# Gathering an expert's tokens with the eight sample rows contracted as eight partitions instead of a zero-padded 128

## The chip, the cores and the metric

The kernel runs on one core of one Trainium2 chip. The metric is the device time of one launch in microseconds (us). The time before is 1201.73 us, the median of three runs (1200.85 to 1202.31).

## The reference

One inference step of a two-layer decoder trunk over a prompt of 256 tokens and a sample group of 8 tokens, 264 tokens in all, with a model width of 1024. Each layer computes, cut to what matters here:

```python
n = rms_norm(h, norm_mix[i]);  z = n @ w_in[i]            # seven sections of 1024 columns
# branch A: causal conv -> gated linear recurrence -> * gelu -> @ w_a_out
# branch B: gate -> causal conv -> gate -> @ w_b_out
h = h + (sigmoid(m_a) * out_a + sigmoid(m_b) * out_b) @ w_o[i]
n2 = rms_norm(h, norm_ffn[i])
h = h + (swiglu(n2, ...) if i % 2 == 0 else moe_swiglu(n2, ...))
h = h + sigmoid(rms_norm(h, norm_ple[i]) @ w_ple_gate[i]) * (p[i] @ w_ple_proj[i])
```

and the mixture of experts of layer 1, which the change is in:

```python
logits = x @ router                       # 8 experts, float32
top_v, top_i = top_k(logits, 2);  top_w = softmax(top_v)
comb = einsum(top_w, one_hot(top_i))      # weight of each token for each expert
for e in range(8):
    out = out + comb[..., e:e+1] * swiglu(x, w_gu[e], w_dn[e])   # w_gu 1024x3072, w_dn 1536x1024
```

All weights come in float32 from device memory.

## The kernel before

Tokens stand in the free dimension (264 columns), the width on the 128 partitions in 8 chunks. A float32 weight unit of 128x2048 elements (1 MB) is loaded by SyncE, split by ScalarE into a float16 high part and by VectorE into a float16 low part, and TensorE makes three products per weight chunk (high by high, high by low, low by high). In the dense stages these have 264 columns (L556 to L558). Weight units rotate through four slots, so TensorE's unit n frees the slot for unit n+4.

In the mixture-of-experts stage each expert works only on its own tokens, packed into CAP = 96 slots. What is done for expert e:

- `one_hot` (VectorE, L1702) writes `sel[e % 2]`, three blocks of 128 tokens by 96 slots, with a one where a token has a slot. Block t = 2 is meant for the 8 sample tokens; its other 120 rows are zero since `pos` was filled with -1 there.
- `gather(e, g)` (TensorE, L783) for g = 0 to 3 picks the expert's columns of the normalized activations: for two width chunks and for the high and the low part it accumulates three products of `nt` (tokens on the partitions, 128 width columns) by `sel` (96 columns). `nt[:, :, 2, :]` holds the 8 sample tokens in its first 8 partitions. For g = 3 the routing weights `prs` are gathered in the same way, with `sel` as the stationary side and 2 columns.
- `by_token(e)` (TensorE, L800) transposes `sel` into 96 slots by tokens, three transposes of 128 columns, for the later scatter.
- ScalarE copies each filled bank out (`gathered`, L1185, and `by_token`, L1193).
- `gate_up` (L848 to L850, twelve units of 48 products with 96 columns), `down` (L863, six units of float32 products with 512 columns) and `scatter` (L809, L810) then compute the expert.

All is written out in program order for each engine. TensorE does the gathers of expert e + 2 between the units of expert e + 1: `gather` 0 and 1, `down`, `gather` 2 and 3, two `gate_up` units, `by_token`. For expert 0 the gathers stand ahead of everything else of the stage, and for expert 1 there is no `down` between the halves yet. A gather waits for its bank of two to be copied out, and the first `gate_up` unit of an expert for the last copies. SyncE's queue loads 18 MB per expert and waits for free slots.

Since `nt` lies over memory that held other data, GpSimd clears `nt[:, :, 2, :]` at L476 once the recurrence branch of layer 1 is done with it (`ga_ready`), and ScalarE waits for that (`nt_clear`, L1135) before it writes the rows of the tokens there.

The functions that are changed:

Of the kernel before, what the change touches and what calls it, by code (L numbers as in the profile page):

```python
# [7 lines left out]
F16 = mybir.dt.float16  # L8
# [4 lines left out]
P = 128  # L13
SEQ, NSAMP, D, LAYERS = 256, 8, 1024, 2
# [18 lines left out]
CAP = 96  # L33
SPILLS = -(-T // CAP) - 1
TOK = ((0, P), (P, P), (SEQ, NSAMP))
# [56 lines left out]
def program(nc, a, o):  # L92

    ctx = ExitStack()
    with ctx:
        def sb(name, shape, dt=F32):
            return ctx.enter_context(nc.sbuf_tensor(name, shape, dt))

        def sem(name):
            return ctx.enter_context(nc.semaphore(name))  # L100
# [40 lines left out]
        prs = sb("prs", [P, 3, NE + 1, 2], F16)  # L141
# [9 lines left out]
        identh = sb("identh", [P, P], F16)  # L151
# [25 lines left out]
        nt = w1_half[:, 0:6 * D].rearrange("p (s t n) -> p s t n", s=2, t=3)  # L177
        at = 3 * D
# [11 lines left out]
        at = 4 * C * CAP  # L190
        sel = [ga_flat[:, at + i * 3 * CAP:at + (i + 1) * 3 * CAP].rearrange("p (t n) -> p t n", t=3) for i in range(2)]
# [41 lines left out]
        ga_ready, gb_ready, xm_ready = sem("ga_ready"), sem("gb_ready"), sem("xm_ready")  # L233
        st_ready, rows_out = sem("st_ready"), sem("rows_out")
        hid_ready = sem("hid_ready")
        mask_ready, pos_ready = sem("mask_ready"), sem("pos_ready")
        sel_ready, nt_clear = sem("sel_ready"), sem("nt_clear")
        sc_full, sc_done = sem("sc_full"), sem("sc_done")
        csl_ready = sem("csl_ready")
        ys_ready = sem("ys_ready")  # L240
# [18 lines left out]
        at = AX_H  # L259
        for l in range(LAYERS):  # L260
# [4 lines left out]
            at = AX_NORM[-1]  # L265
# [8 lines left out]
            at = AX_PLE[-1]  # L274
# [144 lines left out]
        def _(pool):  # L419
# [52 lines left out]
                    pool.wait_ge(const_ready, N_CONST + 1)  # L472
                    side_gates(l + 1)

            pool.wait_ge(ga_ready, 4 * LAYERS)
            nc.gpsimd.memset(nt[:, :, 2, :], 0.0).then_inc(nt_clear, 1)  # L476
            pool.wait_ge(aux_done, AX_POS)
            spilled = pool.value_load(flag[0:1, 0:1], min_val=0, max_val=1)
            gu = a["moe_w_gu"][0].rearrange("e (c p) (g j m) -> p e g j c m", p=P, g=2, j=EC)
# [1 line left out]
            with pool.If(spilled > 0):  # L481
                with pool.Fori(0, SPILLS) as p:
                    with pool.Fori(0, NE) as e:
# [6 lines left out]
                        with pool.Fori(0, C) as j:  # L490
                            pool.wait_ge(sp_used, (p * NE + e) * (EC + C) + (j + (EC + 1)))
                            src = dn[:, bass.ds(e, 1), bass.ds(j, 1), :, :]
                            for g in range(2):
                                c = EC // 2
# [10 lines left out]
        def _(pe):  # L505
            ax = [0]

            def aux_bank():

                i = ax[0]  # L510
                ax[0] += 1
                if i >= 4:
                    pe.wait_ge(aux_done, i - 3)
                return aux[:, i % 4, :]
# [161 lines left out]
            for k in range(3):  # L676
                for u in range(SEC):
                    at = {2 * i: [(hid_ready, 4 * k + i + 1)] for i in range(4)} if u == 0 else None
# [6 lines left out]
            bank = aux_bank()  # L685
            for c in range(C):
                if c % 2 == 0:
                    pe.wait_ge(nf_ready, 4 * 4 + c // 2 + 1)
                last = nc.tensor.matmul(bank[0:NE, 0:T], rt[:, c, :], nf[:, c, :], start=(c == 0), stop=(c == C - 1))
            last.then_inc(aux_full, 1)  # L690
            bank = aux_bank()
            pe.wait_ge(aux_done, AX_LGT)
            for t, (lo, n) in enumerate(TOK):
                last = nc.tensor.transpose(bank[0:n, t * NE:(t + 1) * NE], lgt[:, lo:lo + n], ident[0:NE, 0:NE])
# [14 lines left out]
            bank = aux_bank()  # L709
            for t, (lo, n) in enumerate(TOK):  # L710
                last = nc.tensor.transpose(bank[0:NE, lo:lo + n], rank[0:n, t, :], ident[0:n, 0:n])
# [3 lines left out]
            bank = aux_bank()  # L715
            for t, (lo, n) in enumerate(TOK):
                nc.tensor.transpose(bank[0:n, t * NE:(t + 1) * NE], cum[:, lo:lo + n], ident[0:NE, 0:NE])
            nc.tensor.matmul(bank[0:1, 3 * NE:3 * NE + 1], over[:], ones[0:NE, 0:1], start=True,
                             stop=True).then_inc(aux_full, 1)
# [10 lines left out]
            with pe.If(spilled > 0):  # L730

                with pe.Fori(0, SPILLS) as p:
                    with pe.Fori(0, NE) as e:
# [3 lines left out]
                        for c in range(C):  # L737
                            bank = aux[:, c // 4, (c % 4) * CAP:(c % 4 + 1) * CAP]
                            for i in range(6):
                                t, n = i // 2, TOK[i // 2][1]  # L740
                                nc.tensor.matmul(bank, nt[0:n, i % 2, t, c * P:(c + 1) * P], sel[0][0:n, t, :],
                                                 start=(i == 0), stop=(i == 5))
                        for t, (_, n) in enumerate(TOK):
                            last = nc.tensor.matmul(aux[0:CAP, 2, 0:2], sel[0][0:n, t, :], prs_e[0:n, t, :],
                                                    start=(t == 0), stop=(t == 2))
                        slots_by_token(aux[:, 3, :], sel[0]).then_inc(sp_gat, 1)
                        with pe.Fori(0, EC) as j:
# [3 lines left out]
                            for g in range(2):  # L751
                                for k in range(C):
                                    w = ow[:, g * 1024 + k * P:g * 1024 + (k + 1) * P]
                                    last = nc.tensor.matmul(acc[:, g, 0:CAP], w, xg_f[:, k, :], start=(k == 0),
                                                            stop=(k == C - 1))
                            last.then_inc(sp_used, 1)
                        with pe.Fori(0, C) as j:
                            pe.wait_ge(sp_hid, (q + 1) * EC + 1)
                            pe.wait_ge(sp_w, (q * (EC + C) + j) * 32 + (EC + 1) * 32)
                            for k in range(EC):  # L760
                                last = nc.tensor.matmul(acc[0:CAP, 2, 0:P], hid_f[:, k, :], ow[:, k * P:(k + 1) * P],
                                                        start=(k == 0), stop=(k == EC - 1))
# [4 lines left out]
                                             stop=True).then_inc(sp_sc, 1)  # L767
# [6 lines left out]
            def fill_bank(key):  # L774

                k = FILL[key]
                assert k == fills[0]
                fills[0] += 1
                if k >= 2:
                    pe.wait_ge(fill_done[k % 2], k // 2)  # L780
                return aux[:, k % 2, :], fill_full[k % 2]

            def gather(e, g):  # L783

                bank, full = fill_bank(("g", e, g))
                if g == 0:
                    pe.wait_ge(sel_ready, e + 1)
                for c in (2 * g, 2 * g + 1):
                    for s in range(2):
                        at = (c % 2 * 2 + s) * CAP  # L790
                        for t in range(3):
                            last = nc.tensor.matmul(bank[:, at:at + CAP], nt[:, s, t, c * P:(c + 1) * P],  # L792
                                                    sel[e % 2][:, t, :], start=(t == 0), stop=(t == 2))
                if g == 3:
                    for t in range(3):
                        last = nc.tensor.matmul(bank[0:CAP, 4 * CAP:4 * CAP + 2], sel[e % 2][:, t, :],
                                                prs[:, t, e, :], start=(t == 0), stop=(t == 2))
                last.then_inc(full, 1)

            def by_token(e):  # L800
                bank, full = fill_bank(("t", e, 0))
                for t in range(3):
                    last = nc.tensor.transpose(bank.bitcast(F16)[0:CAP, t * P:(t + 1) * P], sel[e % 2][:, t, :], identh[:])
                last.then_inc(full, 1)

            def scatter_into(bank, e, c):
                pe.wait_ge(ys_ready, 2 * e + c // 4 + 1)
# [62 lines left out]
            for g in range(4):  # L870
                gather(0, g)
            by_token(0)
            for e in range(-1, NE):
                for g in range(DN_U):
                    if e + 1 < NE:
                        gate_up((e + 1) * GU_U + 2 * g)
                        gate_up((e + 1) * GU_U + 2 * g + 1)
                    if e >= 1 and g < 2:
                        scatter(e - 1, (4 * g, 4 * g + 1))
                    if e + 2 < NE and g == 2:  # L880
                        gather(e + 2, 0)
                        gather(e + 2, 1)
                    if e + 2 < NE and g == 3:
                        by_token(e + 2)
                    if e >= 0:
                        down(e * DN_U + g)
                    if e >= 1 and g < 2:
                        scatter(e - 1, (4 * g + 2, 4 * g + 3))
                    if e + 2 < NE and g == 2:
                        gather(e + 2, 2)  # L890
                        gather(e + 2, 3)
# [14 lines left out]
            for g in range(2):  # L906
                pe.wait_ge(nf_ready, 4 * 6 + 2 * g + 2)
                for t, (lo, n) in enumerate(TOK):
                    bank = aux_bank()
                    for c in range(4):  # L910
                        last = nc.tensor.transpose(bank[0:n, c * P:(c + 1) * P], nf[:, 4 * g + c, lo:lo + n], ident[:])
# [4 lines left out]
        def _(act):  # L916
            ax, ots, prs = [0], [0], [0]

            def aux_bank():
                i = ax[0]  # L920
                ax[0] += 1
                act.wait_ge(aux_full, i + 1)
                return aux[:, i % 4, :]
# [191 lines left out]
            for k in range(3):  # L1115
                for u in range(SEC):
                    n = N_DN + SEC * k + u
# [8 lines left out]
            bank = aux_bank()  # L1126
# [3 lines left out]
            def rows_of_tokens(s):  # L1130
                for t, (_, n) in enumerate(TOK):
                    nc.scalar.activation(nt[0:n, s, t, :], aux_bank().bitcast(F16)[0:n, :],
                                         ACT.Copy).then_inc(aux_done, 1)

            act.wait_ge(nt_clear, 1)  # L1135
            rows_of_tokens(0)
            nc.scalar.activation(mask_t, aux_bank()[0:NE, 0:T], ACT.Copy).then_inc(aux_done, 1)
            from_vector()
# [1 line left out]
            bank = aux_bank()  # L1140
            for t, (_, n) in enumerate(TOK):
                nc.scalar.activation(pos[0:n, t, 0:NE], bank[0:n, t * NE:(t + 1) * NE], ACT.Copy)
# [723 lines left out]
```

## Time and profile before

| | us |
|---|---|
| median of 3 runs | 1201.73 (1200.85 to 1202.31) |
| the profiled execution | 1200.85 |
| its span, first to last instruction | 1199.2 |
| TensorE busy | 1168.0 (97%) |
| VectorE busy | 870.7 (73%) |
| ScalarE busy | 628.7 (52%) |
| GpSimd busy | 26.7 (2%) |
| mean granted TensorE clock | 0.993 |

A matmul record of TensorE runs from its start to its modelled end and overlaps the next one's; what a product costs in a row of products is therefore the distance between two starts, and not the duration of its record. The weight loads ("PEld") have records of their own. Shapes of TensorE's rows read as partitions contracted * columns of the stationary side, then the moving side.

### The profile page before, as it was taken

What the parts mean: (1) busy time and instruction counts of PE and PEld (TensorE: products, weight loads), DVE (VectorE), ACT (ScalarE), POOL (GpSimd) and SP (SyncE); (2) the same over time, 40 slices, a digit from 0 to 9 for tenths busy, and PEclk for the clock granted to TensorE, in tenths of its full rate; (3) what the DMA queues carried; (4) which work ended last, traced back from release to release, by engine and by line L of the source; (5) the groups of instructions that cost most, each with busy time, mean ns of one, the idle gap of its engine ahead of it and who ended that gap; (6) DMA issues with size and microseconds to landing.
All of it is one profiled execution on the core that took longest, in us unless ns stands there. A gap on an engine that the chain in (4) does not pass through costs nothing.

```text
span 1199.2 us, 27341 instructions
## 1 busy us (share of the span) xinstructions
PE 1168.0 (97%) x11977; PEld 933.3 (78%) x11977; DVE 870.7 (73%) x962; ACT 628.7 (52%) x613; POOL 26.7 (2%) x60
## 2 busy tenths in 40 slices
PE   7999999999999999899999997999999999999998
PEld 4888888878888888688888884877777777777456
DVE  5986886877666568994988676777676676767465
ACT  4555744455555446447564436765555555654232
POOL 4000001000000001000001000000000000000000
PEclk8999999999999999999999998999999999999999
DMA  9665665636656554365575555999999999999501
GB/s 268 215 210 178 200 210 190 195 121 211 209 183 202 195 193 147 117 204 184 177 228 193 183 204 188 395 397 408 385 382 377 398 378 377 397 376 330 206 1 37
DMA packets 171067, 289.31 MB, mean 241 GB/s; under 512 B 5195, under 2 KB 132187, under 8 KB 170954
## 3 DMA queue, kind: packets, MB, share of 16 engines
q1 hardware_dynamic: 169242, 283.71, 66.8%
q0 software_dynamic: 1728, 4.16, 1.2%
q8 instruction: 78, 1.28, 0.4%
q14 instruction: 19, 0.16, 0.0%
HBM read 286.53 MB, written 1.52 MB: 240 GB/s over the span
## 4 chain that ended last, share of the span: by engine, by line
PE 89%; DVE 8%; ACT 2%; issue 1%; DMA 0%; ACTq 0%; SPq 0%; DVEq 0%
PE acc L556 16%; PE acc L558 16%; PE acc L557 16%; PE aux L863 14%; PE acc L848 6%; PE acc L850 5%; PE acc L849 5%; PE acc L541 2%; PE acc L548 2%; PE acc L542 2%; PE aux L792 1%; DVE wl L1265 1%; DVE xb L1345 1%; PE aux L645 1%; DVE sa L1293 1%; DVE rstd L1326 1%
## 5 line engine op out<-in xcount | busy, mean ns | idle before, releaser
L556 PE MATMUL acc<-xn,wh 128*128 128x264 f16 x1424 | 393.0, 276 | 2.2 <-DVE wl L1265 2.2
L558 PE MATMUL acc<-xn,wl 128*128 128x264 f16 x1424 | 393.0, 276 | 0.0
L557 PE MATMUL acc<-xn,wh 128*128 128x264 f16 x1424 | 393.0, 276 | 0.0
L1265 DVE SCALAR_TENSOR_TENSOR wl<-raw,wh 128x2048 f16<-128x2048 f32 x124 | 283.5, 2289 | 104.9 <-ACT wh L935 104.3
L935 ACT ACTIVATE wh<-raw 128x2048 f16<-128x2048 f32 x124 | 235.6, 1903 | 0.1
L848 PE MATMUL acc<-ga,wh 128*128 128x96 f16 x1536 | 199.8, 206 | 1.7 <-issue 1.1
L849 PE MATMUL acc<-ga,wh 128*128 128x96 f16 x1536 | 199.7, 206 | 0.0
L850 PE MATMUL acc<-ga,wl 128*128 128x96 f16 x1536 | 199.7, 206 | 0.0
L1271 DVE SCALAR_TENSOR_TENSOR wl<-raw,wh 128x2048 f16<-128x2048 f32 x64 | 144.3, 2287 | 60.6 <-ACT wh L944 60.6
L944 ACT ACTIVATE wh<-raw 128x2048 f16<-128x2048 f32 x64 | 122.1, 1910 | 101.0 <-PE acc L850 97.3
L556 PEld LDWEIGHTS acc<-xn,wh 128*128 128x128 f16 x1424 | 139.3, 98 | 23.4 <-ACT wh L935 2.5
L849 PEld LDWEIGHTS acc<-ga,wh 128*128 128x128 f16 x1536 | 150.4, 98 | 8.5 <-issue 8.3
L848 PEld LDWEIGHTS acc<-ga,wh 128*128 128x128 f16 x1536 | 150.5, 98 | 7.8 <-issue 7.6
L557 PEld LDWEIGHTS acc<-xn,wh 128*128 128x128 f16 x1424 | 139.3, 98 | 21.1
L558 PEld LDWEIGHTS acc<-xn,wl 128*128 128x128 f16 x1424 | 139.3, 98 | 20.9
L850 PEld LDWEIGHTS acc<-ga,wl 128*128 128x128 f16 x1536 | 150.4, 98 | 0.0
L979 ACT ACTIVATE ot<-acc 128x528 f32<-128x528 f32 x47 | 28.6, 609 | 124.3 <-PE acc L558 97.3
L1271 DVE SCALAR_TENSOR_TENSOR wl<-sa,wh 128x2048 f16<-128x2048 f32 x16 | 36.7, 2292 | 32.7 <-ACT wh L944 32.7
L944 ACT ACTIVATE wh<-sa 128x2048 f16<-128x2048 f32 x16 | 30.6, 1911 | 25.8 <-PE acc L850 25.7
L556 PE MATMUL acc<-w,wh 128*128 128x264 f16 x144 | 39.7, 276 | 0.0
L557 PE MATMUL acc<-w,wh 128*128 128x264 f16 x144 | 39.7, 276 | 0.0
L558 PE MATMUL acc<-w,wl 128*128 128x264 f16 x144 | 39.7, 276 | 0.0
(279 smaller groups left out, 1647.8 us busy)
## 6 DMA issues: line engine op xcount, KB each, us to landing
raw<-in_moe_w_gu SPq DMA_DIRECT2D x64, 1024.0 KB, 10.3
raw<-in_w_in SPq DMA_DIRECT2D x56, 1024.0 KB, 5.1
raw<-in_ffn_w_gu SPq DMA_DIRECT2D x24, 1024.0 KB, 5.2
sa<-in_moe_w_gu SPq DMA_DIRECT2D x16, 1024.0 KB, 9.2
xb<-in_moe_w_gu SPq DMA_DIRECT2D x16, 1024.0 KB, 10.7
raw<-in_ffn_w_dn SPq DMA_DIRECT2D x12, 1024.0 KB, 5.2
ya<-in_moe_w_dn SPq DMA_DIRECT2D x10, 1024.0 KB, 7.9
sg<-in_moe_w_dn SPq DMA_DIRECT2D x10, 1024.0 KB, 7.4
```

Source lines behind the costliest of these rows:

```text
L556: nc.tensor.matmul(bank, hi, x[:, 0, x0 + k, :], start=(k == 0), stop=False)
L557: nc.tensor.matmul(bank, hi, x[:, 1, x0 + k, :], start=False, stop=False)
L558: last = nc.tensor.matmul(bank, lo, x[:, 0, x0 + k, :], start=False, stop=(k == k_chunks - 1))
L848: nc.tensor.matmul(bank, hi, x[:, 0, k, :], start=first, stop=False)
L849: nc.tensor.matmul(bank, hi, x[:, 1, k, :], start=False, stop=False)
L850: last = nc.tensor.matmul(bank, lo, x[:, 0, k, :], start=False, stop=end)
L863: last = nc.tensor.matmul(aux[0:CAP, 2 + half, :], hid_e[:, 2 * g + k, :], w[:, k, half * 512:(half + 1) * 512], start=(2 * g + k == 0), s ...
L935: nc.scalar.activation(wh[:, s, 0:size], raw_slot[s][:, 0:size], ACT.Copy, scale=WS).then_inc(hi_done, 1)
L944: nc.scalar.activation(wh[:, j % SLOTS, :], g_slot[j % G_SLOTS], ACT.Copy, scale=WS).then_inc(g_hi, 1)
L979: nc.scalar.activation(dst, psum_ready(n), func, scale=scale).then_inc(evac_done, 1)
L1265: op(V.scalar_tensor_tensor(out=wl[:, s, 0:size], in0=raw_slot[s][:, 0:size], scalar=WS, in1=wh[:, s, 0:size], op0=ALU.mult, op1=ALU.subtr ...
L1271: op(V.scalar_tensor_tensor(out=wl[:, j % SLOTS, :], in0=g_slot[j % G_SLOTS], scalar=WS, in1=wh[:, j % SLOTS, :], op0=ALU.mult, op1=ALU.su ...
```

## The change

The third product of each accumulation, the one of the sample tokens, takes 8 partitions of both operands instead of 128. The same holds for the routing weights. `by_token` calls the helper that the spill path already has (`slots_by_token`), whose third transpose reads 8 partitions and writes 8 columns instead of 128. With that the other 120 rows of the third block are read no longer, and GpSimd's memset, its wait and ScalarE's wait for it go.

```diff
-            pool.wait_ge(ga_ready, 4 * LAYERS)
-            nc.gpsimd.memset(nt[:, :, 2, :], 0.0).then_inc(nt_clear, 1)
             pool.wait_ge(aux_done, AX_POS)
...
                         at = (c % 2 * 2 + s) * CAP
-                        for t in range(3):
-                            last = nc.tensor.matmul(bank[:, at:at + CAP], nt[:, s, t, c * P:(c + 1) * P],
-                                                    sel[e % 2][:, t, :], start=(t == 0), stop=(t == 2))
+                        for t, (_, n) in enumerate(TOK):
+                            last = nc.tensor.matmul(bank[:, at:at + CAP], nt[0:n, s, t, c * P:(c + 1) * P],
+                                                    sel[e % 2][0:n, t, :], start=(t == 0), stop=(t == 2))
                 if g == 3:
-                    for t in range(3):
-                        last = nc.tensor.matmul(bank[0:CAP, 4 * CAP:4 * CAP + 2], sel[e % 2][:, t, :],
-                                                prs[:, t, e, :], start=(t == 0), stop=(t == 2))
+                    for t, (_, n) in enumerate(TOK):
+                        last = nc.tensor.matmul(bank[0:CAP, 4 * CAP:4 * CAP + 2], sel[e % 2][0:n, t, :],
+                                                prs[0:n, t, e, :], start=(t == 0), stop=(t == 2))
                 last.then_inc(full, 1)
 
             def by_token(e):
                 bank, full = fill_bank(("t", e, 0))
-                for t in range(3):
-                    last = nc.tensor.transpose(bank.bitcast(F16)[0:CAP, t * P:(t + 1) * P], sel[e % 2][:, t, :], identh[:])
-                last.then_inc(full, 1)
+                slots_by_token(bank, sel[e % 2]).then_inc(full, 1)
...
-            act.wait_ge(nt_clear, 1)
             rows_of_tokens(0)
```

The helper, unchanged, with `TOK = ((0, 128), (128, 128), (256, 8))`:

```python
def slots_by_token(bank, one_hot):
    for t, (lo, n) in enumerate(TOK):
        last = nc.tensor.transpose(bank.bitcast(F16)[0:CAP, lo:lo + n], one_hot[0:n, t, :], identh[0:n, 0:n])
    return last
```

TensorE's row at the start of the expert stage, before: expert 0's gathers (L792, L796), its `by_token` (L803) and the first products of `gate_up`. Names are the tiles written and read; the sizes are those of the output, so the number of partitions contracted isn't in them.

```order
L769 UNCONDITIONAL_BRANCH
L792 MATMUL aux<-ga,w 128x96 x48
L796 MATMUL aux<-prs,ga 96x2 x3
L803 MATMUL aux<-identh,ga 96x128 x3
L848 MATMUL acc<-ga,wh 128x96
L849 MATMUL acc<-ga,wh 128x96
L850 MATMUL acc<-ga,wl 128x96
```

The same place now:

```order
L767 UNCONDITIONAL_BRANCH
L790 MATMUL aux<-ga,w 128x96 x48
L794 MATMUL aux<-prs,ga 96x2 x3
L724 MATMUL aux<-identh,ga 96x128 x2
L724 MATMUL aux<-identh,ga 96x8
L844 MATMUL acc<-ga,wh 128x96
L845 MATMUL acc<-ga,wh 128x96
L846 MATMUL acc<-ga,wl 128x96
```

Nothing moved: the third transpose writes 8 columns, and every third of the 48 and the last of the 3 contract 8 partitions. It is the same for the other experts, except that their 48 stand in two rows of 24.

GpSimd's row behind the last row outputs of layer 1, before:

```order
L468 DMA out_lru_h_prompt<-rows 16x1x64
L468 DMA out_lru_h_sample<-rows 8x1024
L476 MEMSET w 128x2x1024
L478 TENSOR_LOAD flag
L478 ISA x2
```

and now:

```order
L468 DMA out_lru_h_prompt<-rows 16x1x64
L468 DMA out_lru_h_sample<-rows 8x1024
L476 TENSOR_LOAD flag
L476 ISA x2
L479 COMPARE_AND_BRANCH
```

The memset of `nt` (which lies in the tile `w1`, here `w`) is gone, and the read of the spill flag follows the last output directly.

## Rows read from the trace of the kernel before

**Rows 1.** The page: span, TensorE's busy time, shares of the chain that ended last.

```profile
span 1199.2 us, 27341 instructions
...
PE 1168.0 (97%) x11977; PEld 933.3 (78%) x11977; DVE 870.7 (73%) x962; ACT 628.7 (52%) x613; POOL 26.7 (2%) x60
...
PE 89%; DVE 8%; ACT 2%; issue 1%; DMA 0%; ACTq 0%; SPq 0%; DVEq 0%
```

**Rows 2.** Stretches: length, busy time and count by engine, granted clock, DMA.

```profile
744.00:749.00 5.00, 4.58 (x54) 4.37 (x54) 2.43 (x2) 2.74 (x7) 0.00 (x0) 0.50 0.19 35
749.00:750.00 1.00, 0.96 (x15) 0.99 (x16) 0.01 (x1) 0.11 (x1) 0.00 (x0) 0.60 1.00 406
...
1149.00:1152.50 3.50, 3.50 (x11) 1.40 (x12) 3.36 (x7) 0.00 (x0) 0.00 (x0) 0.52 0.00 0
...
800.00:1060.00 260.00, 260.00 (x3639) 188.76 (x3638) 180.88 (x166) 144.01 (x125) 0.00 (x0) 1.00 1.00 388
```

**Rows 3.** The group of L792: count, busy time, mean ns, idle time before.

```profile
L792 PE MATMUL aux<-ga,w 128*128 128x96 f16 x384 | 20.6, 215 | 4.6 <-issue 3.2 <-ACT ga L1185 1.4
```

**Rows 4.** TensorE in time, 6 to 12.5 us: start, duration, instruction; full clock.

```profile
7.53 0.14 PEld L604 LDWEIGHTS aux<-ident,w 128*128 128x128 f32 x1
...
7.58 0.14 PEld L605 LDWEIGHTS aux<-ident,w 128*128 128x128 f32 x1
7.69 0.27 PE L605 MATMUL aux<-ident,w 128*128 128x128 f32 x1
7.89 0.13 PEld L606 LDWEIGHTS aux<-ident,w 8*128 8x128 f32 x1 [0.17 <-issue]
...
8.05 0.14 PEld L604 LDWEIGHTS aux<-ident,w 128*128 128x128 f32 x1
```

**Rows 5.** The same view a little later, at the lower clock.

```profile
10.38 0.47 PE L604 MATMUL aux<-ident,w 128*128 128x128 f32 x1
...
10.65 0.42 PE L605 MATMUL aux<-ident,w 128*128 128x128 f32 x1
...
11.00 0.27 PE L606 MATMUL aux<-ident,w 8*128 8x8 f32 x1
11.20 0.18 PEld L604 LDWEIGHTS aux<-ident,w 128*128 128x128 f32 x1
```

**Rows 6.** All engines in time, 733.3 to 733.8 us.

```profile
732.92 1.02 ACT L1132 ACTIVATE w<-aux 128x1024 f16<-128x1024 f16 x1 [0.38 <-PE aux L702]
733.21 0.61 PE L702 MATMUL aux<-identh,xn 128*8 128x128 f16 x8
...
733.74 0.11 PEld L583 LDWEIGHTS acc<-identh 128*128 128x128 f16 x2
```

**Rows 7.** TensorE in time from 831.1 us, where 96 partitions follow 128.

```profile
831.14 0.21 PE L850 MATMUL acc<-ga,wl 128*128 128x96 f16 x1
831.18 0.28 PE L809 MATMUL aux<-gb 96*128 96x264 f16 x1
```

**Rows 8.** Expert 1's two halves of gathers in time.

```profile
763.29 1.18 PE L792 MATMUL aux<-ga,w 128*128 128x96 f16 x24
765.89 1.19 PE L792 MATMUL aux<-ga,w 128*128 128x96 f16 x24 [1.42 <-ACT ga L1185]
```

**Rows 9.** Pieces of the chain that ended last: start, length, what.

```profile
744.06 4.02 PE aux L792 x48
...
798.80 1.02 PE aux L792 x24
799.82 3.48 PE aux L863 x8
```

**Rows 10.** GpSimd in time, 600 to 760 us: the memset.

```profile
658.71 1.82 POOL L476 MEMSET w<- 128x2048 f16 x1
```

**Rows 11.** VectorE in time: one operation before and beside the memset.

```profile
650.88 2.29 DVE L1265 SCALAR_TENSOR_TENSOR wl<-raw,wh 128x2048 f16<-128x2048 f32 x1 [2.49 <-ACT wh L935]
...
657.23 2.29 DVE L1265 SCALAR_TENSOR_TENSOR wl<-raw,wh 128x2048 f16<-128x2048 f32 x1 [1.53 <-ACT wh L935]
```

More of the change, by code:

```diff
@@ L236, in program @@
         mask_ready, pos_ready = sem("mask_ready"), sem("pos_ready")
-        sel_ready, nt_clear = sem("sel_ready"), sem("nt_clear")
+        sel_ready = sem("sel_ready")
         sc_full, sc_done = sem("sc_full"), sem("sc_done")
```

## The prediction

> **What bounds the kernel.** I read the head of the page first: TensorE is busy for 97% of the span, and the chain that ended last lies on it for 89% [rows 1]. Since the change is in the expert stage, the next view is the busy time by stretch: from 800 to 1060 us TensorE is busy for 260.00 of 260.00 us at full clock, VectorE for 181 and ScalarE for 144 [rows 2]. The DMA share there is 1.00 too, at 388 GB/s, so I looked whether TensorE waits for a transfer. It does not: it has no idle time in the stretch, and 406 GB/s was moved a little earlier. So in this stage every nanosecond that TensorE gains or loses in a gather is one of the kernel, as long as TensorE doesn't speed up by more than 406/388, or 4.6%.
>
> Then what a gather costs. L792 has 384 records with 206 ns or more each, but they overlap [rows 3]. In the chain, 24 of them take 1.02 us and `down` follows at once (798.80 + 1.02 = 799.82) [rows 9]: 42.5 ns for a product of 96 columns at 2.4 GHz. For expert 0 it is 4.02 us for 48, or 84 ns [rows 9], as the granted clock there is 0.50, the level of 1.2 GHz [rows 2]. All products of L792 together are some 8 x 48 x 42.5 ns, about 18 us with expert 0's share, 1.5% of the kernel. No view so far shows what 8 partitions instead of 128 would change. The last view does: TensorE in order of time, where the trace already has 8-partition instructions between full ones, with the weight loads beside them.
>
> **What a change of the partition count costs.** In the opening transposes L604 and L605 contract 128 partitions and L606 contracts 8. Between two full ones the next weight load starts while the first still streams: L604's at 7.53, L605's at 7.58, and L605's product at 7.69 [rows 4]. At L606 this overlap is gone. Its load starts only at 7.89, 0.20 us after L605's product. The streaming of 128 float32 columns is 0.11 us of that (7.58 to 7.69, from the end of L604's load to the next product), and 0.09 us is a stall. The way back has it again: from L606's load at 7.89 to L604's at 8.05 are 0.16 us, of which the load takes about 0.055 (7.53 to 7.58) and 8 columns almost nothing, so 0.09 to 0.10 is stall. In float16 the width of the output shows the same price: the eight transposes with 8 columns of weights at 733.21 take 0.61 us as records, their starts are 0.056 us apart (0.61 less one record of 0.22, by 7), the last starts at 733.60, is through at 733.65, and the next full load starts at 733.74, again 0.09 us later [rows 6]. It isn't any odd shape that does this: 96 partitions after 128 follow in 0.04 us, the normal distance [rows 7].
>
> At the lower clock L604 to L605 is 0.27 us with 0.06 of exposed load, so 0.21 of streaming. L605 to L606 is 0.35, a stall of 0.14, and L606 to the next load is 0.20, again 0.14 after load and columns [rows 5].
>
> I read this as the array running empty before its partition setting changes, in both directions. The page "TensorEngine Tiling (Array Packing)" of the Trainium skill, section Key Properties, says that changing the tiling mode, and not only the tile, drains TensorE. By that rule the trace agrees with its 0.09 us. The page "TensorE: Matmul & The Clock Gate", in its table of goals, holds that one product over 32 partitions takes as long as one over 128; by this rule alone the gathers would cost what they do now.
>
> **The sum, part by part.**
>
> *Gather products.* Every accumulation of three has one change to 8 partitions and one back. At full clock that is 2 x 0.093 us, and after each the weight load, hidden so far, is exposed; for float16 that is about 0.01 us (a row of 24 from rest takes 1.19 us against 1.18 [rows 8]). The eight-partition product itself stays at 96 columns, 42.5 ns. So +0.206 us for an accumulation that takes 0.128 now. An expert has 16 of them: +3.30 us. Bounds: 0 (no drain for true products, since the rows above are transposes), 1.6 (one direction only), 4.5 (16 x 2 x 0.14, the stall of [rows 5] at either clock). I take 3.30, since the float32 and the float16 rows give the same stall.
>
> *Routing weights* (three products of 2 columns, 96 wide as weights, whose load I estimate from the float32 row at 0.04 us): 2 x 0.093 + 0.04 + 0.04 + 0.01, about +0.28. *The transposes of `by_token`*: 2 x 0.093, loads of 0.05, less 0.05 since 120 of 128 columns go: +0.19. Both bounded by 0 (−0.05 for the transposes) and about 0.4.
>
> Together +3.77 us for an expert at full clock, and +26.4 for experts 1 to 7. Of the first half of expert 1's gathers part is hidden: behind it TensorE now idles 1.42 us until ScalarE has copied a bank out [rows 8], and that copy doesn't wait for the added time. This takes off 1.4: +25.0.
>
> *Expert 0*, at 1.2 GHz [rows 2]: 16 x (2 x 0.14 + 0.02) = 4.8, routing weights 0.4, transposes 0.2: +5.4. TensorE has nothing else to do there, and `gate_up` waits for the gathers, so all of it counts.
>
> *The clock.* It was 0.50 while expert 0's gathers ran and full again at 750 [rows 2], soon after `gate_up` began. With thinner work ahead of it, I expect the return to come later, with `gate_up` running a few us at half speed, each of which loses half: between 0 and 3 us, I take 1.2. Expert 1's 48 products stand in one row with only the wait between them, now some 5 us of thin work, and the clock may fall behind them as it did at 1149, where it stayed at 0.52 for 3.5 us [rows 2], a loss of about 1.7. I take 1.0 for it, bounds 0 and 3.4.
>
> *The memset* is 1.82 us on GpSimd at 658.7 [rows 10]. ScalarE's first copy behind it starts at 732.92 [rows 6], 72 us after it ended, so its wait never held anything. Beside the memset VectorE's operation takes 2.29 us, as it does without it [rows 11]. GpSimd's next work is a read of a flag much later. Cost and gain: 0, and with the cover gone 0 still, as no one stands behind it.
>
> *What slower gathers trigger.* ScalarE copies a bank when it is full, so its weight copies behind `gathered` start up to 1.6 us later; it has 116 us idle in 260 and is up to four units ahead. DMA gets slack. 0.
>
> Sum: 25.0 + 5.4 + 1.2 + 1.0 = 32.6 us. The profiled execution took 1200.85, which gives 1233.5; it lies 0.9 below the median of the runs shown, so the forecast is 1234 us, 2.7% slower.
>
> **Rivals.**
>
> 1. *The clock falls in every expert.* Each expert then has a stretch of half speed after its gathers: 1.7 us lost for a stretch like that at 1149 [rows 2], six more experts, +10: 1244, and with stretches twice as long 1254. For it: thin bursts of 24 products grow from 1.02 to 2.7 us. Against: each has dense work ahead of and behind it, 3.48 us of `down` between the halves [rows 9]. 12%.
>
> 2. *Half the stall*: one direction only, or part hidden under the neighbours. Some 16 of the 32 us: 1217. For it: the float16 rows of the trace show only one way back. Against: [rows 4] has both. 6%.
>
> 3. *No stall for true products.* All the rows with a stall are transposes with an identity. Then only 120 columns per expert go, 8 x 0.05: 1201.3, no change. This would also be the time if the changed kernel kept its third product on the full array. Against: the rows tell a change of shape from none and not one kind of content from another. 4%.
>
> 4. *The short product runs beside its neighbour*, the case on the other side: if an 8-partition product can overlap the next full one, its 42.5 ns vanish, 8 x 17 x 0.0425 = 5.8 us less: 1196. It decides for faster from the point at which a change costs under 20 ns instead of 93. For it speaks that 8 partitions need little of the array. Against: L606 overlaps with nothing on either side [rows 4]. 3%. The clock gate page, section on the mechanism of packing, has weight loads pass a running product where the row groups differ; here the groups of the full product include those of the short one, and no run yet shows which holds.
>
> **How the numbers follow.** My forecast has 75%; its own range, from the bounds of the stall and the clock, is 1224 to 1242. To hold the time 8 times in 10 the range takes in most of rival 1 and not rivals 2 to 4: 1221 to 1249. A run can tell about 0.2%, or 2.4 us, from no change. Faster by more: rival 4, 3%. Within: rival 3, 4%. Slower: 93%.
>
> **What the profile will show.** If I am right: the 24 products of a half take about 2.7 us (8 x 0.334) instead of 1.02; the load of the third product of each accumulation starts some 0.13 us after the second product, and not before that has streamed; an idle "issue" stands at TensorE's loads; expert 0's gathers take about 9 us at 0.50; an expert's cycle is about 3.8 us longer than now; DMA share falls below 1.00. Wrong: halves of 1.0 us (rival 3) or 0.7 (rival 4), a clock under 1.00 in 800 to 1060 (rival 1), or TensorE idle behind ScalarE there.

## The result

The changed kernel takes 1236.62 us (median of four timed runs, 1234.82 to 1239.66) against 1202.02 before, a ratio of 1.0291 (95% interval 1.0266 to 1.0317): 2.9% slower. The profiled execution took 1241.73 us, with a span of 1240.1; the single runs lie 7 us apart, those before 3, and that spread turned out to be part of the answer.

### The profile page after: what moved, and what is told of

It reads as the page before. It is cut to its first block, busy times and chain, and to the rows that moved or that the text cites. A ratio compares the mean times of both kernels' runs of the same rounds, so it can differ in the third digit from the quotient of the medians.

```text
span 1240.1 us, 27339 instructions
## 1 busy us (share of the span) xinstructions
PE 1211.8 (98%) x11977; PEld 957.4 (77%) x11977; DVE 871.0 (70%) x962; ACT 629.4 (51%) x613; POOL 24.9 (2%) x59
## 4 chain that ended last, share of the span: by engine, by line
PE 89%; DVE 7%; ACT 2%; issue 1%; DMA 0%; ACTq 0%; SPq 0%; DVEq 0%
PE acc L554 15%; PE acc L556 15%; PE acc L555 15%; PE aux L859 14%; PE acc L844 6%; PE acc L846 5%; PE acc L845 5%; PE aux L790 3%; PE acc L539 2%; PE acc L546 2%; PE acc L540 2%; DVE wl L1260 1%; DVE xb L1340 1%; PE aux L643 1%; DVE rstd L1321 1%; PE aux L594 1%
## 5 line engine op out<-in xcount | busy, mean ns | idle before, releaser
L844 PE MATMUL acc<-ga,wh 128*128 128x96 f16 x1536 | 212.2, 212 | 0.2 <-issue 0.2
L845 PE MATMUL acc<-ga,wh 128*128 128x96 f16 x1536 | 212.0, 212 | 0.0
L846 PE MATMUL acc<-ga,wl 128*128 128x96 f16 x1536 | 212.0, 212 | 0.0
L845 PEld LDWEIGHTS acc<-ga,wh 128*128 128x128 f16 x1536 | 155.6, 101 | 7.8 <-issue 7.6
L844 PEld LDWEIGHTS acc<-ga,wh 128*128 128x128 f16 x1536 | 155.5, 101 | 6.7 <-issue 6.4
L846 PEld LDWEIGHTS acc<-ga,wl 128*128 128x128 f16 x1536 | 155.6, 101 | 0.0
L790 PE MATMUL aux<-ga,w 128*128 128x96 f16 (+1 forms) x384 | 46.1, 219 | 3.3 <-issue 3.2
L790 PEld LDWEIGHTS aux<-ga,w 128*128 128x128 f16 (+1 forms) x384 | 27.2, 96 | 25.0 <-issue 6.9
L554 PE MATMUL acc<-w,wh 128*128 128x264 f16 x144 | 39.7, 276 | 0.0
```

What stands on the lines that cost most here:

```text
L554: nc.tensor.matmul(bank, hi, x[:, 0, x0 + k, :], start=(k == 0), stop=False)
L790: last = nc.tensor.matmul(bank[:, at:at + CAP], nt[0:n, s, t, c * P:(c + 1) * P], sel[e % 2][0:n, t, :], start=(t == 0), stop=(t == 2))
L844: nc.tensor.matmul(bank, hi, x[:, 0, k, :], start=first, stop=False)
L845: nc.tensor.matmul(bank, hi, x[:, 1, k, :], start=False, stop=False)
L846: last = nc.tensor.matmul(bank, lo, x[:, 0, k, :], start=False, stop=end)
```

## The profile after

The head of the page, to be held against [rows 1]: busy time by engine, the granted clock in 40 slices, the DMA share, and the shares of the chain that ended last.

```profile
span 1240.1 us, 27339 instructions
...
PE 1211.8 (98%) x11977; PEld 957.4 (77%) x11977; DVE 871.0 (70%) x962; ACT 629.4 (51%) x613; POOL 24.9 (2%) x59
...
PEclk7999999999999999999999997999999999999999
DMA  9665665646555654465666647899898897988601
...
PE 89%; DVE 7%; ACT 2%; issue 1%; DMA 0%; ACTq 0%; SPq 0%; DVEq 0%
```

VectorE and ScalarE do what they did, to within 0.7 us. The count of matmul records is the same. All the time went onto TensorE, whose busy time grew by 44 us, so the added time is covered by its records and doesn't show as idle time. GpSimd lost its memset, 1.8 us (experiment 1 puts it back).

The pieces of the chain that ended last, as [rows 9]:

```profile
745.34 7.31 PE aux L790 x48
...
809.21 2.57 PE aux L790 x24
811.78 3.60 PE aux L859 x8
...
862.34 2.57 PE aux L790 x24
...
917.07 2.57 PE aux L790 x24
```

A half of 24 products takes 2.57 us instead of 1.02, and the `down` behind it 3.60 instead of 3.48, since the last change back stands at its start. Expert 0's 48 products take 7.31 instead of 4.02. From one expert's first half to the next (a cycle, in what follows) it was 49.38 us each time, as in this stretch of the trace before:

```profile
798.80:848.18 49.38, 49.38 (x699) 35.98 (x696) 34.57 (x32) 27.39 (x23) 0.00 (x0) 1.00 1.02 406
```

Now it is 53.13 (809.21 to 862.34) or 54.73 (862.34 to 917.07). The two values are 1.60 apart, so the loss has two parts.

The first part is in TensorE's weight loads in order of time. These are five consecutive loads of one half: two full ones, one of eight partitions, and two full ones again.

```profile
811.04 0.11 PEld L790 LDWEIGHTS aux<-ga,w 128*128 128x128 f16 x2
...
811.23 0.09 PEld L790 LDWEIGHTS aux<-ga,w 8*128 8x128 f16 x1
...
811.38 0.11 PEld L790 LDWEIGHTS aux<-ga,w 128*128 128x128 f16 x2
```

The two full loads follow each other at once (x2 in 0.11 us). The eight-partition load starts 0.19 us after the first of them, and the next full load 0.15 us after it; the accumulation thus takes 0.34 us (811.38 less 811.04), where it took 0.128 (1.02 us for eight). There are 128 such accumulations in the groups of L790, next to [rows 3]; the first row is `gate_up`, in which TensorE now idles for 0.2 us in all, where the page before had 1.7:

```profile
L844 PE MATMUL acc<-ga,wh 128*128 128x96 f16 x1536 | 212.2, 212 | 0.2 <-issue 0.2
...
L790 PE MATMUL aux<-ga,w 128*128 128x96 f16 x256 | 34.5, 219 | 3.3 <-issue 3.2
L790 PE MATMUL aux<-ga,w 8*128 8x96 f16 x128 | 27.9, 218 | 0.0
```

The mean duration of a record hides the loss: 219 and 218 ns against 215. The distances show it.

The second part is in the granted clock. Stretches as in [rows 2] (length, busy time and count of TensorE, its loads, VectorE, ScalarE and GpSimd, clock, DMA share, GB/s): the start of expert 0's `gate_up`, the stretch behind the second half of expert 1's gathers, most of the cycles together, one cycle with a slow stretch, and that stretch itself.

```profile
754.00:758.00 4.00, 4.00 (x53) 4.00 (x52) 0.00 (x0) 0.08 (x2) 0.00 (x0) 0.50 1.02 414
...
773.00:779.75 6.75, 6.75 (x75) 5.87 (x74) 1.86 (x2) 1.59 (x4) 0.00 (x0) 0.50 0.96 353
...
800.00:1080.00 280.00, 280.00 (x3588) 199.72 (x3586) 180.03 (x165) 142.36 (x120) 0.00 (x0) 0.98 0.92 354
...
862.34:917.07 54.73, 54.73 (x696) 39.11 (x694) 34.66 (x33) 27.49 (x23) 0.00 (x0) 0.97 0.90 349
...
871.97:875.37 3.40, 3.40 (x48) 3.40 (x45) 0.15 (x1) 0.45 (x2) 0.00 (x0) 0.50 1.01 408
```

Before, the clock was 1.00 from 800 to 1060 [rows 2]. Now it drops to the level of 1.2 GHz from 872 to 875.4, right behind the second half of the gathers, and again with the same length at 926.6, 981.2, 1035.8 and 1090.4: five times in six experts. In such a stretch `gate_up` runs at half speed and 1.6 us is lost. In 754 to 758, where expert 0's `gate_up` begins, the clock is 0.50 as well, and it stays there until 759.3; before it was back at 750. It falls behind expert 1 too, from 773.0 to 779.8, in the second half of the gathers (3.18 us long) and in the `gate_up` behind it. Before, it was 1.00 there:

```profile
760.00:800.00 40.00, 37.98 (x735) 33.21 (x732) 35.22 (x27) 30.18 (x26) 0.00 (x0) 1.00 1.00 389
```

The DMA share from 800 us on fell to 0.92: the transfers now wait for TensorE.

Added up from the starts of the gathers in both traces, which differ by 1.3 us at expert 0 already, behind stages in which nothing is changed: from expert 0's first gather to expert 2's +9.1 us (54.7 became 63.9), six cycles of +3.75 make +22.5, five falls of 1.6 make +8.0, and behind the last expert nothing. With the 1.3 this is 40.9, the difference of the spans. Where the 1.3 us come from stays open. The clock of the opening was low for 13.6 us in place of 6.8, but the profiles of experiments 2 and 6 begin expert 0's gathers 1.6 and 0.8 us late as well, with less low clock in the opening than the kernel before.

## Experiments

### 1. The memset put back

```diff
+            pool.wait_ge(ga_ready, 4 * LAYERS)
+            nc.gpsimd.memset(nt[:, :, 2, :], 0.0).then_inc(nt_clear, 1)
             pool.wait_ge(aux_done, AX_POS)
...
+            act.wait_ge(nt_clear, 1)
             rows_of_tokens(0)
```

> The changed kernel with GpSimd's memset of the third block and the two waits for it put back; the contractions over 8 partitions stay. My theory (the memset was hidden on both sides, all of the loss is in TensorE's gathers): the time of the changed kernel, 1234 to 1242 us, halves of 24 products in 2.6 to 2.7 us, and the same clock falls behind the gathers, in as many experts as chance gives it, so single runs several us apart. Rival (taking away the memset cost something, by what GpSimd or ScalarE does earlier): 2 us or more away from that on the fast side.

Measured: 1238.28 us (1234.61 to 1238.42), ratio to the kernel before 1.0294 (1.0277 to 1.0311), the same as the changed kernel's within its interval. The two kinds of cycle are there again, in the stretches of this run:

```profile
807.32:860.44 53.12, 53.12 (x696) 37.50 (x694) 34.56 (x32) 27.50 (x23) 0.00 (x0) 1.00 0.98 372
860.44:915.17 54.73, 54.73 (x697) 39.11 (x694) 34.56 (x32) 27.50 (x23) 0.00 (x0) 0.97 0.91 352
```

This execution had three falls from 800 us on and not five. The memset is worth nothing that these runs can tell, and the number of falls differs from one execution to the next with the same products in the same order.

### 2. The short products grouped

```diff
-                for c in (2 * g, 2 * g + 1):
-                    for s in range(2):
-                        at = (c % 2 * 2 + s) * CAP
-                        for t in range(3):
-                            last = nc.tensor.matmul(bank[:, at:at + CAP], nt[:, s, t, c * P:(c + 1) * P],
-                                                    sel[e % 2][:, t, :], start=(t == 0), stop=(t == 2))
+                for ts in ((0, 1), (2,)):
+                    for c in (2 * g, 2 * g + 1):
+                        for s in range(2):
+                            at = (c % 2 * 2 + s) * CAP
+                            for t in ts:
+                                n = TOK[t][1]
+                                last = nc.tensor.matmul(bank[:, at:at + CAP], nt[0:n, s, t, c * P:(c + 1) * P],
+                                                        sel[e % 2][0:n, t, :], start=(t == 0 and at == 0),
+                                                        stop=(t == 2 and at == 3 * CAP))
```

> The kernel before, with the 16 third products over 8 partitions per expert, but the four of a bank stand together behind its eight full ones; routing weights and by_token stay on 128 partitions, the memset stays. 4 changes there and back per expert instead of 16, with the same number of short products. Theory (each change of the partition count empties the array, 0.207 us there and back): 4 x 0.207 = 0.83 us per expert, 5.8 for seven, 1.2 for expert 0 at the lower clock, 0.4 hidden behind expert 1's first half: 1208.6 us. A half of 24 products takes 1.43 us. Rival (an 8-partition product is slow by itself, some 0.14 us in any order): 16 x 0.1 x 2 per expert as in the changed kernel, about 1228 us or more, halves of 2.6 us.

The start and stop marks of the accumulations move to the first and the last product of the bank.

Measured: 1210.69 us (1210.15 to 1210.73), ratio 1.0073 (1.0056 to 1.0089). The chain and one cycle:

```profile
803.37 1.33 PE aux L794 x24
808.31 1.33 PE aux L794 x24
```
```profile
803.37:853.62 50.25, 50.25 (x699) 36.23 (x696) 34.57 (x32) 27.39 (x23) 0.00 (x0) 1.00 1.02 405
```

With the same number of short products and a quarter of the changes, a cycle grows by 0.87 us (50.25 less 49.38) where 0.83 was expected and the changed kernel has 3.75. A half takes 1.33 us, nearer to the 1.43 of the theory than to the rival's 2.6. The short product is not slow by itself; the change of the partition count is. The total came out 2 us above the expectation. In the profile 1.6 us of it stand ahead of expert 0's gathers, where nothing is changed, and from there to expert 2 it is 3.0 us more than before where 1.6 was expected: the clock was low for 10.2 us around expert 0 instead of 6.8, and it fell for 3.4 us behind expert 1.

### 3 and 4. The third product over 96 and over 64 partitions

The kernel before, with `for t, n in enumerate((P, P, 96))` or `64` in place of `for t in range(3)` in `gather`, the operands cut to `[0:n]`, and `by_token` as it was.

> The kernel before with the third products of gather and of the routing weights over 96 of the 128 partitions; by_token and the memset stay. Theory (what costs is a change of the array's setting, and 96 partitions use the setting of 128, as the scatter's rows do): 1202 us, halves of 1.02 us. Rival (any product with fewer partitions than its neighbour costs): up to the changed kernel's 1235 us.

> The same with 64 partitions in the third product. Theory (64 rows is a setting of its own): as slow as 8 partitions less the transposes' share, 1231 to 1239 us, halves of 2.6 us. Rival a (only a quarter of the array is a setting of its own, 64 rows run as 128): 1202 us. Rival b (the cost follows the rows left out): halfway, about 1218 us.

Measured: 96 partitions 1202.33 us, ratio 1.0006 (0.9996 to 1.0016); 64 partitions 1234.96 us, ratio 1.0276 (1.0257 to 1.0294). The first half and the cycle of the one:

```profile
799.08 1.05 PE aux L792 x24
```
```profile
799.08:848.52 49.44, 49.44 (x698) 36.04 (x696) 34.56 (x32) 27.39 (x23) 0.00 (x0) 1.00 1.02 407
```

and of the other:

```profile
809.26 2.59 PE aux L792 x24
```
```profile
809.26:862.20 52.94, 52.94 (x696) 37.42 (x694) 34.56 (x33) 27.50 (x23) 0.00 (x0) 1.00 0.98 376
```

The cost is a step. 96 rows cost 0.06 us in a cycle, 64 rows cost 3.56, and that is as much as 8 rows without the transposes' share. It follows neither the rows left out nor the mere fact of a shorter operand. The profile of the 64-partition kernel has no fall from 800 us on, though its halves last as long as those of the changed kernel. The edge lies between 96 and 64 partitions; no run here looked in between. The Trainium skill ("TensorEngine Tiling (Array Packing)", Available Configurations) lists row tilings of 128, 64 and 32 rows. The three sizes tried fit that list if 96 partitions count with 128 and 8 with 32.

### 5. The transposes alone

The kernel before with `by_token` calling `slots_by_token`.

> The kernel before with one edit of the change alone: by_token calls the helper, so its third transpose contracts 8 partitions and writes 8 columns; gathers and memset as before. Theory: one change there and back in each by_token, 0.19 us less the 120 columns, which my sum has in it already: from the start of the first transpose to what follows the third 0.34 us instead of 0.17, so +0.17 us for an expert and +1.3 to 1.6 us in all, 1203.3 us, hardly told from no change by the clock on the wall, but by the trace. Rival (the columns saved are what counts): 1201.5 us, third transpose 0.055 us after the second.

Measured: 1203.77 us (1203.28 to 1204.54), ratio 1.0018 (1.0009 to 1.0027). The cycle:

```profile
800.47:850.06 49.59, 49.59 (x698) 36.10 (x696) 34.56 (x32) 27.39 (x23) 0.00 (x0) 1.00 1.02 404
```

It grew by 0.21 us, against the 0.17 expected here and the 0.19 of the prediction. Eight times 120 columns saved lose to eight changes there and back. This edit alone makes the kernel slower, by 0.2%, with an interval just clear of no change; the cycle is the firmer reading, since part of the difference between the two profiles stands ahead of the expert stage.

### 6. All products over 8 partitions

```diff
-                            last = nc.tensor.matmul(bank[:, at:at + CAP], nt[:, s, t, c * P:(c + 1) * P],
-                                                    sel[e % 2][:, t, :], start=(t == 0), stop=(t == 2))
+                            last = nc.tensor.matmul(bank[:, at:at + CAP], nt[0:NSAMP, s, t, c * P:(c + 1) * P],
+                                                    sel[e % 2][0:NSAMP, t, :], start=(t == 0), stop=(t == 2))
...
```

The products of the routing weights are cut in the same way.

> The kernel before in which all three products of each accumulation, and of the routing weights, contract only the first 8 partitions (so 240 of the 256 prompt tokens are left out of every expert's input). Twice as many short products per expert as full ones were, 51 against 17 short in the changed kernel, but only a change there and back for a half. Theory: 2 x 0.21 us per expert, +3.5 us in all, 1205.4 us; a half of 24 products takes 1.2 us, the short products stand 0.042 us apart among themselves, and the clock stays 1.00 from 800 us on. Rival a (short products are slow by themselves): as the changed kernel or slower. Rival b (what lowers the clock in the changed kernel is how few rows of the array are in use): clock under 1.00 behind the gathers here too, 1.6 us each time.

Measured: 1206.58 us (1205.97 to 1206.79), ratio 1.0043 (1.0027 to 1.0058). A half in the chain, one cycle, the stretch from 800 us, and one behind expert 1's gathers:

```profile
801.45 1.12 PE aux L792 x24
```
```profile
801.45:851.25 49.80, 49.80 (x696) 36.05 (x697) 34.57 (x33) 27.42 (x23) 0.00 (x0) 1.00 1.02 406
...
800.00:1080.00 280.00, 280.00 (x3900) 202.10 (x3897) 191.67 (x171) 155.57 (x132) 0.00 (x0) 1.00 0.99 385
...
767.90:770.90 3.00, 3.00 (x41) 2.98 (x39) 2.26 (x2) 0.76 (x3) 0.00 (x0) 0.50 1.05 415
```

A cycle is 0.42 us longer, two changes there and back. 24 short products in a row take hardly more than 24 full ones. From 800 us on the clock stays at 1.00, so few rows in use did not lower it behind any of the six later experts. Behind expert 1 it did fall, for 3.4 us, which the expectation did not look at: there TensorE idles 1.4 us between the two halves, and the kernel before, with the same idle time and full products, kept its clock. So rival b isn't excluded where idle time adds to it. The total is 1.2 us above the expectation, and lies again in the start of the stage and ahead of it.

### 7. The gathers spread

```diff
-                    if e + 2 < NE and g == 2:
-                        gather(e + 2, 0)
-                        gather(e + 2, 1)
-                    if e + 2 < NE and g == 3:
+                    if e + 2 < NE and g in (2, 3):
+                        gather(e + 2, 2 * (g - 2))
+                    if e + 2 < NE and g == 4:
                         by_token(e + 2)
...
-                    if e + 2 < NE and g == 2:
-                        gather(e + 2, 2)
-                        gather(e + 2, 3)
+                    if e + 2 < NE and g in (2, 3):
+                        gather(e + 2, 2 * (g - 2) + 1)
```

ScalarE's copies and VectorE's slot weights move with them. The gathers of expert 1, which have no `down` between them, still run as two bursts of 24 products.

> The changed kernel with its gathers spread: one gather of 12 products at a time (gather 0, down, gather 1, two gate_up units, gather 2, down, gather 3, two units, by_token) instead of two; the same instructions in number and kind. Theory (the clock falls behind the gathers since a half of 2.6 us has the array empty more than half the time; a fall costs 1.6 us): no fall from 800 us on, and with none the changed kernel's sum of stalls alone is left: 1232 to 1234 us, runs within 2 us of each other instead of 7. Rival (the falls come from elsewhere, or from the sum of empty time and not from how it is packed): falls stay, 1236 to 1240 us.

Measured: 1230.96 us, five runs from 1230.56 to 1231.94, ratio 1.0246 (1.0232 to 1.026). One cycle, and the stretch from 800 us:

```profile
807.04:860.19 53.15, 53.15 (x697) 37.53 (x694) 34.47 (x32) 27.42 (x23) 0.00 (x0) 1.00 0.96 365
```
```profile
800.00:1080.00 280.00, 280.00 (x3634) 196.80 (x3633) 181.78 (x166) 143.91 (x122) 0.00 (x0) 1.00 0.94 360
```

No fall from 800 us on, and the cycle is the changed kernel's good one (53.15 against 53.13) each time. So the stalls are all still there and only the falls are gone; the runs came together within 1.4 us, and the time lies 1 us under the expected 1232 to 1234. The profile alone would not show that the spreading did it, since experiment 4's had no fall either, with halves as long as the changed kernel's (2.59 us). Two things speak for it: the five runs, all below every run of the changed kernel, and expert 1's two bursts, which stay 2.57 us long here, with 4.2 us of dense work between them. Behind the second of them the clock fell for 3.4 us, and behind the short bursts never.

The spread of the changed kernel's runs, from 1234.8 to 1241.7, has the size of four or five falls of 1.6 us. Of the unprofiled runs only the mean granted clock is on record, and it fits: 0.979 for the slowest, 0.983 for the three from 1238.4 to 1239.7, 0.985 for the two at 1234.8, and 0.006 of 1240 us is 7.4 us lost. Where in these runs the clock was low isn't recorded. In the profiles it fell five times from 800 us on in the changed kernel's, three times in experiment 1's and never in experiment 4's.

## Why the prediction was right, and where it missed

It said 1234 us, between 1221 and 1249; it measured 1236.6. The price of the stall, which is most of the sum, was right for the reason given. That the total came within 3 us is in part luck: the profiled execution missed the sum by 8.3 us (40.9 against 32.6), nearly all of it falls of the clock, while the median run was 5 us shorter, and the terms at experts 0 and 1 missed in different directions.

*What bounds the stage.* Confirmed. TensorE is busy in 280.00 of 280.00 us after the change too, and a cycle grew by what a stall count gives. The full DMA share was no bound: it fell.

*The price of a change of partition count*, read from L605 and L606 in the opening [rows 4] and from the float16 rows [rows 6]. An accumulation was to grow by 0.206 us at full clock. Over a cycle, experiment 2 gives 0.87 / 4 = 0.22, experiment 4 gives 3.56 / 17 = 0.21, experiment 6 gives 0.42 / 2 = 0.21. A full expert was to cost 3.77 and costs 3.75. That transposes and true products stall alike was the open point of the argument (rival 3); it held. Rival 4 is excluded by the same numbers, rival 2 too. What the runs show is the price of a change and where it applies; that the array runs empty meanwhile is my reading of it, which no row shows as such.

*Expert 0's gathers* missed in size. The step took the stall at the lower clock, 0.14 us [rows 5], twice for each of 16 accumulations and made 4.8 us of it; the 48 products took 7.31 instead of 4.02 us, 3.3 more, or 0.21 an accumulation, the same as at full clock (in experiment 1, where all 48 lie at 0.50, they take 7.43, which is 0.21 too). The rows gave the stall right in one direction: the short product starts 0.212 us after the full one at the lower clock, where 0.080 is normal. I added the exposed load and the way back on top of a product whose own distance then shrank: the second full product follows the first by 0.059 there and not by 0.080.

*The clock* is the step that missed. I had it come back late in expert 0 (1.2 us) and fall behind expert 1 (1.0), and gave falls in every expert 12% as rival 1, since each half has dense work ahead and behind.

- In expert 0 it stayed low until 759.3, so that `gate_up` ran at half speed for 5.4 us instead of 0.8, 2.3 us more lost; but most of that was hidden, as TensorE used to idle in these first units (the 1.7 us that became 0.2).
- Behind expert 1 it was low for 6.8 us and not 3.4, of which 4.7 lie in `gate_up`: 2.3 us lost there, and 0.6 in the second half of the gathers (3.18 against 2.57), for the 1.0 forecast.
- Together with expert 0's gathers, which cost 1.5 us less than forecast, these misses nearly cancel: from expert 0 to expert 2 the sum came out at 9.1 against 10.0.
- From 800 us on it fell in five of six experts in the profiled execution, 8.0 us, for which the forecast had nothing. That is the sign by which rival 1 was to be told, and its price per fall, 1.7 from the stretch at 1149 [rows 2], measured 1.6. I weighed the dense work around a half and not what the half itself had become: 2.6 us of work that used to take 1.0, the rest of it stalls.

How much of the late return in expert 0 is the change's work is uncertain, as this stretch differs between kernels whose gathers cost the same: it lasts 6.8 us in the profile before, 10.2 in that with 96 partitions and 3.4 in experiment 5, against 13.7 in the changed kernel and in experiments 1, 4 and 7. Behind expert 1 the profiles sort better: a fall in all six kernels whose gathers have products over 8 or 64 partitions (6.8 us in the changed kernel, 1 and 4; 3.4 us in 2, 6 and 7), and none in the three others. What decides in which of the later experts it falls when it can fall (five, three or none of six) stays open.

*The memset.* 0 was said, and experiment 1 shows no difference from it.

## What to carry to other kernels

An operand cut to the rows that matter saves TensorE nothing here (24 products over 8 partitions take 1.12 us, over 128 they take 1.02), and it costs 0.2 us there and back wherever it stands among full ones, at 64 and at 8 rows but not at 96. Pad the last tile of a contraction with zeros; where that can't be done, put the short products of a bank together, which cost 0.7% here. Before judging a change of shape, look in the trace for any place where that shape already stands beside the other, and read the distance from weight load to weight load: the durations of the records do not show the stall. Where stalls are packed into a long burst, look at the granted clock behind it too: here it fell behind many of them, which slows dense work that has nothing to do with the change and goes with runs that differ from one another.

## What the runs showed that I had not expected

- The step between 96 and 64 partitions (0.06 against 3.56 us for 17 accumulations), with 64 as expensive as 8.
- A change of the partition count there and back costs the same 0.21 us per accumulation at 1.2 GHz as at 2.4 GHz in this stream.
- A burst of 2.6 us made of stalls, with dense work on both sides, can be followed by 3.4 us at half clock, in five, three and none of six experts in three profiles; from 800 us on the bursts of 1.1 to 1.3 us of experiments 2, 6 and 7 never were.
- Behind expert 1, with TensorE idle for 1.4 us between the halves, the clock fell even when all products were over 8 partitions (experiment 6), and not when all were full.
- Short products among themselves run at the full rate: 24 over 8 partitions take 1.12 us against 1.02, a difference of the size of one change.
